# A new order of the mixer's instructions on four engines of a hybrid decoder layer

### What is the reference?

```python
h = _rms(x, g_pre1) * (1 + sc1) + sh1              # n1
u = einsum(h, w_in)                                # xb | gb | pb: products Q and P
xc, new_conv = _causal_dwconv(xb, conv_buf, w_conv, b_conv)
hr, h_last = _rglru(xc, h0, ...)                   # two gates, decay a = exp(..), scan h = a*h + b
lru_out = hr * gelu(gb)                            # mix
pz = _multiscale_pool(pb, pool_buf, pos0) @ w_pool # Z
m = einsum(concat([lru_out, pz * pool_scale]), w_out)   # product W
x = x + ga1 * _rms(m, g_post1)                     # resid
h2 = _rms(x, g_pre2) * (1 + sc2) + sh2             # n2
up = einsum(h2, w_up)                              # product U, then the gated ConvFFN
f = gelu(conv(up)[..., :D_FF]) * conv(up)[..., D_FF:]
x = x + ga2 * _rms(einsum(f, w_down), g_post2)
```

### What does the change do?

TensorE does the four `W` of tile `k - 1` in a row and `Q(k + 1, 0)` behind them. ScalarE squares two row blocks of tile `k + 1` (`sq1`) ahead of evictions `evP(k, 0)` and `evP(k, 1)`, and does both `rstd` of the norms before `decay`; the eviction `evX(k + 1, 0)` moves behind the fourth `W`'s square. VectorE does `resid(k - 1, 1)` before the first pair of scans and `resid(k - 1, 2)`, two `mix` and the first convolution of the next tile before the second pair. GpSimd casts the next tile's first group between two `hstate`.

```diff
--- before.py
+++ after.py
@@ -670,10 +670,9 @@
                 W(k - 1, 0)
                 W(k - 1, 1)
                 W(k - 1, 2)
+                W(k - 1, 3)
                 if k < NPT:
                     Q(k + 1, 0)
-                W(k - 1, 3)
-                if k < NPT:
                     Q(k + 1, 1)
             for g in range(4):
                 Z(NPT, g)
@@ -958,7 +957,10 @@
                 tanh(k, 2)
                 if k >= 1:
                     evZ(k - 1, 2)
+                    sq1(k + 1, 2)
                 evP(k, 0)
+                if k >= 1:
+                    sq1(k + 1, 3)
                 evP(k, 1)
                 tanh(k, 3)
                 if k == 0:
@@ -984,31 +986,29 @@
                     evG(1, 0)
                     continue
                 evZ(k - 1, 3)
+                rstd1(k + 1, 2, 2)
+                if k >= 2:
+                    rstd2(k - 2, 2)
                 decay(k, 0)
                 decay(k, 1)
                 evP(k, 2)
                 evP(k, 3)
-                sq1(k + 1, 2)
-                sq1(k + 1, 3)
-                rstd1(k + 1, 2, 2)
-                if k >= 2:
-                    rstd2(k - 2, 2)
+                sqW(k - 1, 0)
+                rstdW(k - 1, 0, 1)
                 decay(k, 2)
                 decay(k, 3)
-                sqW(k - 1, 0)
-                rstdW(k - 1, 0, 1)
                 mult(k, 0)
                 sqW(k - 1, 1)
                 rstdW(k - 1, 1, 1)
                 mult(k, 1)
+                sq2(k - 1, 0)
                 sqW(k - 1, 2)
                 rstdW(k - 1, 2, 1)
-                evX(k + 1, 0)
-                sq2(k - 1, 0)
                 sq2(k - 1, 1)
                 rstd2(k - 1, 0)
                 sqW(k - 1, 3)
                 rstdW(k - 1, 3, 1)
+                evX(k + 1, 0)
                 sq1(k + 2, 0)
                 sq1(k + 2, 1)
                 rstd1(k + 2, 0, 2)
@@ -1340,19 +1340,21 @@
                 resid(k - 1, 0)
                 btB(k, 0)
                 btB(k, 1)
+                resid(k - 1, 1)
                 scan(k, 0)
                 scan(k, 1)
                 if k == 0:
                     ev_ada(2)
-                resid(k - 1, 1)
+                resid(k - 1, 2)
+                mix(k, 0)
+                mix(k, 1)
+                conv_of(k + 1, 0)
                 btB(k, 2)
                 btB(k, 3)
                 scan(k, 2)
                 scan(k, 3)
-                resid(k - 1, 2)
-                conv_of(k + 1, 0)
-                for q in range(4):
-                    mix(k, q)
+                mix(k, 2)
+                mix(k, 3)
                 resid(k - 1, 3)
             n2(NPT - 1, 0)
             n2(NPT - 1, 1)
@@ -1557,11 +1559,13 @@
                 if k == 0:
                     g.wait_ge(p_ada, 3)
                     g.dma_start(out=w_out_sb[:].rearrange("p k n -> p (k n)"), in_=w_out).then_inc(d_wout, 16)
-                for q in range(4):
-                    hstate(k, q)
+                hstate(k, 0)
+                hstate(k, 1)
                 if k < NPT:
                     xcast(k + 1, 0)
                     tail_c(k + 1, 0)
+                hstate(k, 2)
+                hstate(k, 3)
                 if k == 0:
                     ada(5)
             load_u(0)
```

### What does the profiler show before the change?

How to read it: one execution, slowest core, us unless ns; L and a number is a source line. 1 busy time by engine, 2 the same in 40 slices (tenths; PEclk the granted TensorE clock), 3 DMA queues, 4 the chain that set the end, 5 groups by cost and what they waited for, 6 DMA issues and landing times.

```text
span 871.8 us, 12972 instructions; the slowest of 8 cores (864.7 to 871.8 us)
## 1 busy us (share of the span) xinstructions
PE 743.6 (85%) x3800; PEld 346.3 (40%) x3800; DVE 535.2 (61%) x809; ACT 451.1 (52%) x860; POOL 266.9 (31%) x315
## 2 busy tenths in 40 slices
PE   0179596897678658599999999999999999999996
PEld 0034222343233334245545454454545444444442
DVE  0025383369597786668888888888888842232232
ACT  3026753667857657466666666666666631211111
POOL 2001281344543734124344434333343320000000
PEclk9989787898989969799999999999999999999999
DMA  9999939343665416852164261212120263224221
GB/s 185 169 168 213 206 67 184 59 161 108 151 205 121 113 71 175 168 146 50 24 122 80 47 117 27 47 26 49 26 49 2 49 181 121 97 97 144 97 97 72
DMA packets 58533, 93.52 MB, mean 107 GB/s; under 512 B 29632, under 2 KB 38220, under 8 KB 57440
## 3 DMA queue, kind: packets, MB, share of 16 engines
q0 software_dynamic: 10848, 35.52, 24.5%
q1 hardware_dynamic: 47064, 55.56, 21.6%
q10 hardware_dynamic: 552, 1.62, 0.6%
HBM read 101.87 MB, written 19.53 MB: 139 GB/s over the span
## 4 chain that ended last, share of the span: by engine, by line
PE 70%; DVE 8%; DMA 7%; issue 7%; ACT 6%; POOL 1%; DVEq 0%; another core or an unknown queue 0%; ACTq 0%; POOLq 0%; SPq 0%
PE ps L597 36%; PE ps L620 17%; DMA sb_stage<-w_ada 4%; PE ps L495 4%; PE ps L434 3%; PE ps L476 2%; DVE sb_rt L1216 2%; DMA modscr<-sb_SC 2%; PE ps L538 1%; PE ps L432 1%; DVE sb_thi L1194 1%; DMA sb_wu<-w_up 1%; PE ps L611 1%; DVE sb_thi L1176 1%; PE ps L558 1%
## 5 line engine op out<-in xcount | busy, mean ns | idle before, releaser
L597 PE MATMUL ps<-sb_h2raw,sb_wu 128*128 128x512 bf16 (+1 forms) x1760 | 335.5, 353 | 2.0 <-ACT sb_h2raw L745 1.7
L597 PEld LDWEIGHTS ps<-sb_h2raw,sb_wu 128*128 128x128 bf16 x1760 | 166.0, 97 | 171.0 <-issue 5.4
L1506 POOL TENSOR_TENSOR sb_fT<-sb_acc 128x510 bf16<-128x510 f32 (+1 forms) x110 | 122.4, 1113 | 221.0 <-ACT sb_acc L894 175.6
L1261 DVE SCALAR_TENSOR_TENSOR sb_acc<-ps,sb_vecs,sb_acc 128x510 f32<-128x510 f32 (+1 forms) x220 | 142.7, 667 | 52.7 <-ACT sb_acc L890 52.7
L890 ACT ACTIVATE sb_acc<-ps,sb_beff,sb_vecs 128x510 f32<-128x510 f32 x176 | 133.5, 777 | 72.4 <-PE ps L597 71.9
L1265 DVE SCALAR_TENSOR_TENSOR sb_acc<-ps,sb_vecs,sb_acc 128x510 f32<-128x510 f32 (+1 forms) x220 | 136.4, 662 | 0.1
L620 PE MATMUL ps<-sb_wdA,sb_fT 128*128 128x512 bf16 x576 | 126.9, 379 | 0.0
L1277 DVE SCALAR_TENSOR_TENSOR sb_rt<-ps,sb_stats,sb_G 128x1024 f32<-128x1024 f32 x16 | 20.5, 1284 | 110.6 <-ACT sb_stats L700 110.6
L620 PEld LDWEIGHTS ps<-sb_wdA,sb_fT 128*128 128x128 bf16 x576 | 56.4, 98 | 68.0
L558 PE MATMUL ps<-sb_w_out_sb,sb_mixT 128*128 128x512 bf16 x272 | 64.9, 397 | 18.5 <-DVE sb_rt L1216 17.2
L901 ACT ACTIVATE sb_rt<-ps 128x1024 f32<-128x1024 f32 x16 | 16.4, 1024 | 121.9 <-PE ps L620 121.9
(11 more groups left out here) (180 smaller groups left out, 787.8 us busy)
## 6 DMA issues: line engine op xcount, KB each, us to landing
sb_stage<-w_ada POOLq DMA_DIRECT2D x6, 2048.0 KB, 59.2
sb_wu<-w_up POOLq DMA_DIRECT2D x22, 512.0 KB, 5.1
sb_x1l<-x1scr SPq DMA_DIRECT2D x17, 512.0 KB, 4.0
yp<-sb_x1l SPq DMA_DIRECT2D x16, 512.0 KB, 2.9
sb_xn<-xp SPq DMA_DIRECT2D x11, 512.0 KB, 8.3
sb_wdA<-w_down POOLq DMA_DIRECT2D x3, 1536.0 KB, 14.7
sb_xr<-xp SPq DMA_DIRECT2D x8, 512.0 KB, 5.5
x1scr<-sb_xr SPq DMA_DIRECT2D x8, 512.0 KB, 4.5
```

Source lines behind the costliest of these rows:

```text
L597: ins = pe.matmul(ps[:, u_bank(n) + h, 0:N], lhsT=wu[:, j % 4, kk, h, :], rhs=h2T[:, kk, c0:c0 + N], start=(kk == 0), stop=(kk == 7))
L1261: c[h] = ch.inc(v.scalar_tensor_tensor(out=a, in0=u_ps(n, h, 1), scalar=v_ffn(h, j, 1), in1=a, op0=ALU.mult, op1=ALU.add))
L1506: g.tensor_tensor(out=fT[:, j, c0:c0 + N], in0=acc[:, n % 3, 0, 0:N], in1=acc[:, n % 3, 1, 0:N], op=ALU.mult).then_inc(g_f, 1)
```

### How fast was the old version?

| what | us |
| --- | --- |
| time before, median of 3 runs | 875.12 (874.96 to 876.63) |
| the profiled execution's own time | 873.38 |
| its span, slowest core (6) | 871.8 |
| TensorE busy | 743.6 (85%) |
| VectorE busy | 535.2 (61%) |
| ScalarE busy | 451.1 (52%) |
| GpSimd busy | 266.9 (31%) |
| first product of `U` starts at | 362.27 |

### What was expected?

VectorE was taken to set the end of a mixer pass, TensorE to bound the FFN. Terms 3.7 + 2.5 - 2.5 - 1 = 2.7 us, up to 1 us more from pass 3, about 3.5 us: 871.6 us, range 867.5 to 875.8.

### Faster or slower?

Change in run time: +0.29%.

| what | before | after |
| --- | --- | --- |
| time, median of 20 runs each (us) | 875.09 | 877.54 |
| ratio, 95% interval | | 1.0029 (1.0022 to 1.0036) |
| the profiled execution's own time | 873.38 | 877.67 |
| its span, slowest core | 871.8 (core 6) | 876.1 (core 3) |
| VectorE busy | 535.2 | 533.0 |

The change makes the kernel 0.29% slower, about 2.5 us. Ratios, and the medians given with the experiments, leave out executions in which a whole die ran slower; in the batch of the first four experiments neighbouring pairs of cores often ran, with the kernel before too, at a mean granted clock near 0.914 with a span some 7 us longer, so for these four I also give the mean span of the cores with a clock above 0.925. That mean is 869.4 us for the kernel before (172 cores), and 871.4 us for the changed kernel in its own batch (144 cores).

What follows compares the result with a forecast made beforehand.

Steps and rivals of the forecast that it cites:

- the term for pass 1: Mixer, pass 1: the later evictions hold up a conditioning product, a loss of about 1 us.
- The norms behind the table load: Mixer, pass 2: squares ahead of the table load bring the norms' statistics 4.7 us earlier, near 226.5 us.
- My allowance of 1 us for GpSimd: Mixer, pass 2: GpSimd slows VectorE where both run and may keep about 1 us of the 4.7 us.
- The reordering of residuals and scans: Mixer: leaves VectorE's work as it is; the fourth output product starts earlier, mostly filling TensorE's own waits; costs in pass 4.
- The last pass: Pass 4: second scans stand behind one more residual and two `mix`; saved states release the `w_up` load; 2.5 us lost.
- The rival: Squared rows not landed, ScalarE stalls before the gates' tanh, 4.7 us vanish: about 877 us; slower by over 0.2% had 0.14.
- the 2.5 of pass 3: Mixer, pass 3: statistics of `n2` move ahead of the decays, gaining about 2.5 us of VectorE's 4.43 us idle.

Runs made afterwards that it cites:

- the first four experiments: Changed kernel with decays early in pass 1, 880.73 us; kernel before with them late, 881.02; changed kernel with old VectorE and GpSimd order, 883.54; old VectorE order in pass 4, 879.32.

### Why was the prediction wrong?

I forecast 871.6 us, faster than the 875.1 us before, from shorter waits of VectorE for the norms' statistics in passes 2 and 3, less small losses in passes 1 and 4. It became 877.5 us, slower, and outside my range of 867.5 to 875.8 us.

**The main cause** is a move in the diff that I read past. In ScalarE's list the square of the first output product `W` went ahead of the decays of groups 2 and 3. In pass 1 that product comes late, behind the last conditioning products, and so ScalarE waits 15.92 us for it with two decays undone. GpSimd's squares of these decays and its pool sums, which had filled a time when VectorE was idle, then run under VectorE's densest stretch and slow it: 26.4 us from the first residual to the next tile's second convolution, where it was 22.7, on every core. That move alone, made on the kernel before, made the stretch 27.4 us long and gave a ratio of 1.0053 (1.0030 to 1.0077). With it undone in the changed kernel, in pass 1 alone, the stretch took 23.6 us; with the order of the last pass undone as well, the kernel took 871.54 us, ratio 0.9956 (0.9939 to 0.9973).

**The step that failed** is the term for pass 1. I put it at "about 1 us", for the later evictions that hold up a conditioning product. The wait ahead of that product (one with `w_ada`) grew by only 0.4 us (2.65 to 3.04), but pass 1 lost 5.1 us up to the next tile's second convolution, 3.7 of them in that stretch of VectorE. I had followed the decays' order only into ScalarE's own time in pass 2, where `W` is ready, and not into pass 1, where it is not.

**The norms behind the table load** gave about what they should. I expected the statistics 4.7 us earlier in pass 2: VectorE's idle ahead of the norm fell from 6.80 to 1.71 us. For pass 3 I expected 2.5 us of the 4.43, and the idle fell to 1.71 us. The kernel before with this part alone took 868.66 us against 875.08, ratio 0.9931 (0.9913 to 0.9948): from one second convolution of the next tile to the following one, pass 2 became 4.5 us shorter, where I had 3.7, and pass 3 2.0 us. My allowance of 1 us for GpSimd slowing VectorE in pass 2 was low: the stretch from the first residual became 1.9 us longer. And in pass 3 I overlooked what stands behind the norm: the first residual then waits for the statistics of `W`, 3.16 us with this part alone and 2.25 us in the changed kernel.

**The reordering of residuals and scans** I took for free, as it "mostly fills TensorE's own waits". It moves the wait on: the second pair of scans now lies between the first and the second convolution of the next tile, which start 10.1 us apart instead of 7.8, and TensorE's long break moves from the gates of the first channel group to those of the second. Ahead of the second gates it waits 5.00 us in pass 2 (0.8 before, by the median of the cores) and 6.69 in pass 3 (2.33 before); ahead of the first gates of pass 3 it waits 0.84 us where it waited 4.03. Behind the break the second gates take 1.01 us for 0.59, and from there to VectorE's last product with the gates' tanh it takes 1.9 us longer in both passes, by the medians of the cores. In pass 3 this and the wait for the statistics of `W` used up the norm's gain: from the second convolution to the first residual it took 27.2 us, 27.1 before, so that the pass gave 1.65 us and not 3.5. What each of the two is worth was not tried. Nor was how much of the break is VectorE's order and how much TensorE's; with VectorE's and GpSimd's old order back, the break was still 3.29 us. No run shows a gain in time from this reordering. Under the late decays the old order of VectorE made pass 1's stretch longer still (27.7 us), but the changed kernel without the late decays and without the new order in the last pass, at a ratio of 0.9956, is no faster than the norms' part alone.

**The last pass** cost about what I forecast: 2.5 us, since the second scans, whose saved states release the load of `w_up`, stand behind one more residual. Measured are 2.9 us (22.5 to 25.4 us from the first residual to the first product of the FFN), and with the old order back in that pass alone it took 22.1 us.

**The rival** that I named, squared rows that have not landed, did not happen: the squares started without a wait. Its time, 877 us, was near the result for another reason, and by my own terms it should have been 876.1 us (875.1 + 2.5 + 1, less the 2.5 of pass 3).

By the shifts of the cores' medians, counted from the first product of `Z` in pass 1, pass 1 took 5.1 us more, pass 2 3.2 less, pass 3 1.65 less and pass 4 2.2 more, in sum 2.4 us more. Of the 5.9 us between forecast and result, about 4.1 are pass 1 and 1.85 pass 3. That the sum meets the 2.45 us between the medians of 20 runs is in part luck: the two traced executions differ by 4.3 us (873.38 and 877.67), and the first product of `Z` already starts 1.45 us later. About 1 us of pass 1's 5.1 is a difference among cores: the last eight conditioning products took over 3 us, and not 1.9, on five of the eight cores, where it was three before. No run shows whether the change causes that.

On VectorE and GpSimd the Trainium skill, page "SBUF — State Buffer", section "Who interferes with whom", says that a VectorE instruction with two SBUF inputs contends with a GpSimd instruction that reads SBUF, and one with at most one SBUF input, outside the two-port modes, does not. The trace agrees: products, scans and the residual's addition became longer (2.34 for 1.29, 3.79 for 2.45 and 1.83 for 1.23 us), the scaling from PSUM did not (1.27 for 1.26 us).

### What carries over to other kernels?

When an operation on an in-order engine moves ahead of others, ask in every pass of the loop what it waits for, and what the operations now behind it release on a third engine; here a 15.9 us wait on ScalarE put off GpSimd's work, and the price was paid on VectorE. Work of GpSimd that reads SBUF belongs where VectorE is idle or reads PSUM, so a change that fills VectorE's idle time has to ask what ran under it. A reorder with several parts is best timed in parts: one part of this one is worth 0.7%, and the others took more than that back.

### What did the runs show of the hardware that I had not expected?

The slowing by GpSimd goes both ways and is large for float32 operations of VectorE with both inputs in SBUF: a pair of products took 1.8 times as long (2.34 us for 1.29), a pair of scans 1.5 times (3.79 for 2.45), and GpSimd's three additions 4.75 us for 3.68. Also, two pairs of scans of the same form in one pass can differ by 1.5 us (4.00 and 2.45 us with the decays late in the kernel before), so a mean per line hides it.
